# Low weight parts in place of the weights, and two more tile buffers, in a decoder layer on eight cores

## The chip, the cores and the metric

The kernel runs on all 8 cores of one Trainium2 chip. Each core computes 64 of the 512 positions, with all weights, and no core talks to another. The metric is device time in microseconds (us) of the slowest core. Engines: TensorE (PE) for matmuls, VectorE (DVE), ScalarE (ACT), GpSimd (POOL, nearly unused here) and SyncE (SP), whose queue issues every transfer (DMA).

## The reference, cut to what matters

One decoder layer over 512 positions of width 2048, all in float32:

```
proj = x @ w_in                                  # 2048 x 7176: b, c, h, q, k, v, o, gates
y_conv  = b * conv3(c * h)                       # causal, width 3
y_mlstm = sigmoid(o) * head_norm(mlstm(q, k, v, gates))   # 4 heads of 256
x = LayerNorm(alpha * x + concat(y_conv, y_mlstm) @ w_out)
hid = conv3(x @ w_up) + bias                     # 2048 x 11264
x = LayerNorm(alpha * x + (silu(gate) * val) @ w_down)    # 5632 x 2048
```

The kernel reads every weight once per core, 4 bytes each, and computes products to nearly float32 exactness: each weight and each activation is split into a high part (rounded) and a low part (the rest), and a product is high x high + low x high + high x low.

## The kernel before, in words

**Tiles.** The weights, and two forms of a window of the input, come as 212 tiles of 128 x 2048 float32 (1 MiB each), in a fixed order of stages: q (tiles 0 to 7), k (to 15), o (to 23), scores (24 to 27), conv_a (to 39), sums (40 to 43), conv_b (to 51), v (52 to 59), conv_c (60 to 63), out (64 to 79), up (80 to 167), down (168 to 211). A tile is worked in two halves of 1024 columns; half i belongs to tile i // 2, and CC = 120 is the first half of conv_c.

**The work on a half.** ScalarE copies the half of the tile buffer `raw` to `w_hi` in the rounding type (line 294, semaphore half_hi). VectorE subtracts: `w_lo` = `raw` - `w_hi` (line 522, half_lo). TensorE multiplies activations with `w_hi`, then with `w_lo` (line 945, half_done after the last). There are SPLIT = 4 buffers of a half each for `w_hi` and for `w_lo`; ScalarE waits with half i until half i - 4 is multiplied. Around this each engine does the other work of the layer at places of the half's count (`after(i)`): norms, gates, taps, copies out of PSUM.

**Order of the transfers.** SyncE issues in one fixed order: the loads of tiles 0 to 211 with a few others between. A waiting SyncE holds all that stand behind. Before it loads tile n it waits until the last tile that used the same buffer has been subtracted (half_lo of both halves). Three loads stand between the tiles: x_rows (the residual input) ahead of tile 62, the two rows of the first norm (ln_rows) ahead of tile 73, those of the second ahead of tile 112.

**The planner of the buffers** (lines 69 to 79). Buffers are numbered: RAW = 7 that are always there, then EARLY = 4, which lie in room that later holds other things (x_rows lies in that of early buffer 0) and may be used by tiles below EARLY_TO = (61, 70, 48, 63) only, then LATE = 4, which may be used from tile LATE_FROM = 69 on. Each tile takes, of the allowed buffers, the one whose last tile is the oldest. From that come two lists:

```python
EARLY_LAST = [max(m for m in range(EARLY_TO[e]) if SLOT[m] == RAW + e) for e in range(EARLY)]
BEFORE = [max((m for m in range(n) if SLOT[m] == SLOT[n]), default=None) for n in range(N_TILES)]
```

EARLY_LAST is the last tile in each early buffer; in this kernel it comes to 51, 61, 42, 62. BEFORE[n] is the tile that used tile n's buffer before; here it is n - 11 in most places (n - 10 to n - 9 for tiles 53 to 68). x_rows waits for EARLY_LAST[0], ln_rows for the larger of EARLY_LAST[2] and EARLY_LAST[3].

In the profile, line 252 issues a tile, line 260 x_rows, lines 263 and 265 wait for and issue ln_rows.

Of the kernel before, what the change touches and what calls it, by code (L numbers as in the profile page):

```python
# [19 lines left out]
F32 = mybir.dt.float32  # L20
F32R = mybir.dt.float32r
# [5 lines left out]
P = 128  # L27
# [15 lines left out]
TW, HW = 2048, 1024  # L43
# [22 lines left out]

RAW, EARLY, LATE, SPLIT = 7, 4, 4, 4
SLOTS = RAW + EARLY + LATE  # L70
EARLY_TO = (CC // 2 + 1, OUT // 2 + 6, V // 2 - 4, CC // 2 + 3)
LATE_FROM = OUT // 2 + 5
SLOT = []
# [3 lines left out]
EARLY_LAST = [max(m for m in range(EARLY_TO[e]) if SLOT[m] == RAW + e) for e in range(EARLY)]  # L77
USES = [SLOT[1:n + 1].count(SLOT[n]) for n in range(N_TILES)]
BEFORE = [max((m for m in range(n) if SLOT[m] == SLOT[n]), default=None) for n in range(N_TILES)]
# [12 lines left out]


WR = 16512
RA = WR + (RAW - 2) * TW * 4 + SPLIT * 2 * HW * 4
RT = RA + 34816
RB = RT + 2 * TW * 4
RC = RB + 32768
# [3 lines left out]
def build(nc, x_ext_t, x_tok, x_scores, x_sums, w_all, const_in, ln1_rows, ln2_rows, out):  # L102
    ctx = ExitStack()
    with ctx:
        def at(name, shape, offset, dt=F32):
            return nc.alloc_sbuf_tensor_at(name, shape, dt, offset=offset)

        def sem(name):
            return ctx.enter_context(nc.semaphore(name))

        raw_at = [WR + 8192 * i for i in range(RAW - 2)] + [RT, RT + 8192]
        raw_at += [RB + 8192 * i for i in range(EARLY)] + [RA + 8192 * i for i in range(LATE)]
        raw = [at(f"raw{i}", [P, TW], offset) for i, offset in enumerate(raw_at)]
        w_hi = [at(f"w_hi{i}", [P, HW], WR + 8192 * (RAW - 2) + 8192 * i, F32R) for i in range(SPLIT)]
        w_lo = [at(f"w_lo{i}", [P, HW], WR + 8192 * (RAW - 2) + 8192 * i + 4096, F32R) for i in range(SPLIT)]

        qg_hi = at("qg_hi", [P, KD, HT + 8], RA, F32R)
        qg_lo = at("qg_lo", [P, KD, HT + 8], RA + 17408, F32R)
        u_hi = at("u_hi", [P, KD, HT], RA, F32R)
        u_lo = at("u_lo", [P, KD, HT], RA + 16896, F32R)  # L120

# [68 lines left out]
        half_hi, half_lo, half_done = sem("half_hi"), sem("half_lo"), sem("half_done")  # L190
# [38 lines left out]
        @block.sync  # L229
        def _(sp):  # L230
            def tile(n):

                first_s, first_u = S // 2, U // 2
                if first_s <= n < first_s + 4:
                    return x_scores[n - first_s]
                if first_u <= n < first_u + 4:
                    return x_sums[n - first_u]
                return w_all[n - 4 * (n >= first_s) - 4 * (n >= first_u)]

            def load(n):  # L240
                if n == LATE_FROM:
                    sp.wait_ge(half_done, CC)
                if BEFORE[n] is not None:
                    sp.wait_ge(half_lo, 2 * BEFORE[n] + 2)
                if n in (0, N_TILES - 1):

                    end_in = first_in if n == 0 else last_in
                    for part in range(2):
                        cols = slice(HW * part, HW * part + HW)
                        sp.dma_start(raw[SLOT[n]][:, cols], tile(n)[:, cols]).then_inc(end_in[part], 16)  # L250
                else:
                    sp.dma_start(raw[SLOT[n]][:, :], tile(n)).then_inc(raw_in[SLOT[n]], 16)  # L252

            sp.dma_start(ext_raw[:, :, :], x_ext_t).then_inc(ext_in, 16)
            for n in range(N_TILES):
                if n == 2:
                    sp.dma_start(consts[:, :], const_in).then_inc(consts_in, 16)
                if n == CC // 2 + 2:
                    sp.wait_ge(half_lo, 2 * EARLY_LAST[0] + 2)
                    sp.dma_start(x_rows[:, :], x_tok).then_inc(x_in, 16)  # L260
                if n == OUT // 2 + 9:
                    sp.wait_ge(y_turned, 2)
                    sp.wait_ge(half_lo, 2 * max(EARLY_LAST[2:]) + 2)
                    for r in range(2):
                        sp.dma_start(ln_rows[:, r, :], ln1_rows[r].partition_broadcast(OWN)).then_inc(ln_in, 16)
                if n == UP // 2 + 32:
                    sp.wait_ge(res_step, 4)
                    for r in range(2):
                        sp.dma_start(ln_rows[:, r, :], ln2_rows[r].partition_broadcast(OWN)).then_inc(ln_in, 16)
                load(n)  # L270
            for g in range(4):
                sp.wait_ge(out_ready, g + 1)
                sp.dma_start(out[:, 512 * g:512 * g + 512], z[0:OWN, 512 * g:512 * g + 512]).then_inc(stored, 16)
            sp.wait_ge(stored, 16 * 4)
# [242 lines left out]
        @block.vector  # L517
        def _(dve):
            def split(i):
                n, s = i // 2, i % SPLIT  # L520
                dve.wait_ge(half_hi, i + 1)
                dve.tensor_tensor(w_lo[s][:, :], raw[SLOT[n]][:, HW * (i % 2):HW * (i % 2) + HW], w_hi[s][:, :].bitcast(F32),  # L522
                                  ALU.subtract).then_inc(half_lo, 1)

            def split_q(g):
# [315 lines left out]
            for i in range(N_HALVES):  # L841
                split(i)
                after(i)
# [7 lines left out]
            for g in range(4):  # L851
                cols = slice(512 * g, 512 * g + 512)
# [8 lines left out]
        def _(pe):  # L861
# [33 lines left out]
            def ready(i):  # L895

                if i == 0:
                    pe.wait_ge(ext_l, 1)
                if K <= i < O and i % 2 == 0:
                    kt = (i - K) // 2  # L900
                    pe.wait_ge(q_l, kt // 4 + 1)
                    if kt == 1:
                        pe.wait_ge(q_tok, 2)
                    if kt >= 2:
                        pe.wait_ge(k_tok, kt - 1)
                if i == S:
                    pe.wait_ge(k_l, 8)
                    pe.wait_ge(gate_w_l, 1)
                if i == U:
                    pe.wait_ge(p_l, 1)  # L910
                if U + 2 <= i < U + 8:
                    pe.wait_ge(u_l, 2 * (i - U) - 2)
                n = GROUP_OF.get(i)
                if n is None:
                    return
                kind, g, first, _ = GROUPS[n]
                if i == first:
                    if n < 2:
                        pe.wait_ge(k_tok, 7)
                    else:  # L920
                        pe.wait_ge(*group_read(n - 2))
                if V <= i < V + 4:
                    pe.wait_ge(u_l, 4 * (i - V) + 4)
                if i == OUT:
                    pe.wait_ge(ym_l, 8)
                if i == OUT + 4:
                    pe.wait_ge(conv_l, 1)
                if i == OUT + 6:
                    pe.wait_ge(conv_l, 2)
                if UP <= i < UP + 8 and i % 2 == 0:  # L930
                    pe.wait_ge(x1_l, (i - UP) // 2 + 1)
                if DN <= i < DN + DN_HALVES and i % 2 == 0:
                    pe.wait_ge(h_l, (i - DN) // 2 + 1)

            def product(i):
                ready(i)
                hi, lo = w_hi[i % SPLIT], w_lo[i % SPLIT]
                pe.wait_ge(half_hi, i + 1)
                todo = terms(i)
                of_window = S <= i < S + 8 or U <= i < U + 8  # L940

                def multiply(dst, x, w, start, stop):

                    left, right = (w, x) if of_window else (x, w)
                    return pe.matmul(dst, left, right, start=start, stop=stop)  # L945

                for x_hi, x_lo, cols, dst, first, _ in todo:
                    multiply(dst, x_hi, hi[:, cols], first, False)
                    if x_lo is not None:
                        multiply(dst, x_lo, hi[:, cols], False, False)  # L950
                pe.wait_ge(half_lo, i + 1)
                for x_hi, _, cols, dst, _, last in todo:
                    done = multiply(dst, x_hi, lo[:, cols], False, last)
                done.then_inc(half_done, 1)

            def turn_q(g):
# [111 lines left out]
            for i in range(N_HALVES):  # L1068
                product(i)
                after(i)  # L1070
# [100 lines left out]
```

## Time and profile before

| | |
|---|---|
| median of 3 runs | 715.84 us (714.97 to 722.67) |
| span of the profiled execution, slowest core (core 7) | 710.1 us |
| spans of the 8 cores | 699.0 to 710.1 us |
| busy: PE, DVE, ACT | 632.4, 600.5, 522.7 us |
| moved by DMA per core | 227.41 MB, mean 320 GB/s |

The span runs from the first to the last instruction; the profiled execution's whole device time is not among the numbers, so what lies around the span is seen only as the difference to the runs: 4.9 us to the fastest, 5.7 us to the median. Matmuls are pipelined and their ends are modelled. Line numbers are those of the kernel before. In a row of the time line, "x6" means six like instructions merged, and the second number is the length of all of them.

### The profile page before, as it was taken

The page shows a single profiled execution, that of the slowest core. Times are in us where ns is not written, and L with a number is a line of the kernel's source. Part 1 is how long each engine was busy: PE and PEld are TensorE (multiplying, and loading weights), DVE is VectorE, ACT ScalarE, POOL GpSimd, SP SyncE. Part 2 cuts the span into 40 slices and gives each one's busy share as a digit, 9 for nine tenths or more (in the row PEclk, how much of TensorE's full clock was granted, in tenths as well). Part 3 has the DMA queues.
Part 4 walks back from the last instruction along what each step waited for, and adds up shares of the span by engine and source line. Part 5 has one row for each costly group of instructions (what it writes and reads, how often), then busy time and mean ns, then how long its engine had stood idle before and what let it go on. Part 6 is the DMA issues. An engine that isn't in the chain of part 4 may idle for free.

```text
span 710.1 us, 8162 instructions; the slowest of 8 cores (699.0 to 710.1 us)
## 1 busy us (share of the span) xinstructions
PE 632.4 (89%) x3017; PEld 403.7 (57%) x3017; DVE 600.5 (85%) x791; ACT 522.7 (74%) x678; POOL 0.9 (0%) x7
## 2 busy tenths in 40 slices
PE   4799999999999998799898899998999984898773
PEld 2456597579687554455455455555555552665352
DVE  3779955887899998798997989998898997798797
ACT  3789747865887866789685878787788875677672
POOL 0000000000000000000000000000000000000000
PEclk9999999999999999799999999999999999799997
DMA  8999999998899999999999999999999999999941
GB/s 271 339 346 342 343 326 341 340 342 288 275 316 345 282 351 344 346 342 347 320 290 337 337 340 349 339 337 327 347 349 344 336 327 347 347 346 336 328 170 31
DMA packets 31860, 227.41 MB, mean 320 GB/s; under 512 B 3595, under 2 KB 3595, under 8 KB 4619
## 3 DMA queue, kind: packets, MB, share of 16 engines
q1 hardware_dynamic: 31821, 226.89, 95.1%
q8 instruction: 24, 0.39, 0.2%
q14 instruction: 15, 0.12, 0.1%
HBM read 226.35 MB, written 0.52 MB: 320 GB/s over the span
## 4 chain that ended last, share of the span: by engine, by line
DMA 42%; PE 30%; DVE 19%; ACT 6%; issue 2%; SPq 1%; DVEq 0%; ACTq 0%
DMA raw<-w_all 42%; PE ps L945 29%; DVE w_lo L522 12%; ACT w_hi L294 3%; DVE ff L738 1%; SPq L252 1%; ACT x_full L400 1%; DVE z L729 1%; PE ps L971 1%; ACT probs L339 0%; DVE z L856 0%; DVE z L760 0%; DVE z L853 0%; DVE z_stat L762 0%; DVE z L756 0%
## 5 line engine op out<-in xcount | busy, mean ns | idle before, releaser
L522 DVE TENSOR_TENSOR w_lo<-raw,w_hi 128x1024 fp32r<-128x1024 f32 x424 | 499.4, 1220 | 81.8 <-ACT w_hi L294 79.7
L294 ACT ACTIVATE w_hi<-raw 128x1024 fp32r<-128x1024 f32 x424 | 434.7, 1058 | 141.7 <-DMA raw<-w_all 89.2
L945 PE MATMUL ps<-w_hi,x_hi 128*66 128x512 f32 x352 | 140.9, 400 | 4.5 <-ACT w_hi L294 2.4
L945 PE MATMUL ps<-w_hi,x_lo 128*66 128x512 f32 x352 | 139.3, 396 | 0.0
L945 PE MATMUL ps<-w_lo,x_hi 128*66 128x512 f32 x352 | 111.7, 399 | 3.4 <-DVE w_lo L522 3.3
L945 PE MATMUL ps<-w_lo,h_t 128*128 128x512 f32 x176 | 65.9, 458 | 14.9 <-DVE w_lo L522 14.7
L945 PE MATMUL ps<-w_hi,ext_hi 128*68 128x512 f32 x160 | 64.5, 403 | 11.2 <-ACT w_hi L294 11.2
L945 PEld LDWEIGHTS ps<-w_lo,x_hi 128*66 128x66 f32 x352 | 47.5, 138 | 40.5 <-DVE w_lo L522 9.4
L945 PEld LDWEIGHTS ps<-w_hi,x_hi 128*66 128x66 f32 x352 | 48.6, 138 | 37.6 <-issue 5.9
L945 PE MATMUL ps<-w_hi,h_t 128*128 128x512 f32 x176 | 60.8, 429 | 9.5 <-DVE h_t L748 5.9
L945 PEld LDWEIGHTS ps<-w_hi,x_lo 128*66 128x66 f32 x352 | 48.7, 138 | 31.6 <-issue 1.2
L945 PE MATMUL ps<-w_hi,ext_lo 128*68 128x512 f32 x160 | 63.8, 399 | 0.0
L945 PEld LDWEIGHTS ps<-w_lo,h_t 128*128 128x128 f32 x176 | 31.7, 206 | 41.1 <-DVE w_lo L522 37.4
L945 PE MATMUL ps<-w_lo,ext_hi 128*68 128x512 f32 x160 | 51.2, 401 | 3.0 <-DVE w_lo L522 2.7
L945 PEld LDWEIGHTS ps<-w_hi,h_t 128*128 128x128 f32 x176 | 35.4, 207 | 21.9 <-DVE h_t L748 6.3
L945 PEld LDWEIGHTS ps<-w_hi,ext_hi 128*68 128x68 f32 x160 | 22.5, 141 | 25.9 <-issue 10.5
L738 DVE SCALAR_TENSOR_TENSOR ff<-ps,consts,ff 128x64 f32<-128x64 f32 x176 | 35.8, 277 | 0.0
L945 PEld LDWEIGHTS ps<-w_lo,ext_hi 128*68 128x68 f32 x160 | 21.8, 140 | 20.4 <-DVE w_lo L522 6.8
L945 PEld LDWEIGHTS ps<-w_hi,ext_lo 128*68 128x68 f32 x160 | 22.6, 141 | 13.6 <-issue 0.8
L425 ACT ACTIVATE ff<-ps,consts 128x64 f32<-128x64 f32 x88 | 28.0, 397 | 0.0
L945 PE MATMUL ps<-w_hi,y_hi 128*66 128x512 f32 x64 | 25.2, 394 | 0.1
L945 PE MATMUL ps<-w_hi,y_lo 128*66 128x512 f32 x64 | 25.2, 393 | 0.0
(154 smaller groups left out, 521.1 us busy)
## 6 DMA issues: line engine op xcount, KB each, us to landing
raw<-w_all SPq DMA_DIRECT2D x202, 1024.0 KB, 29.3
raw<-x_scores SPq DMA_DIRECT2D x4, 1024.0 KB, 27.7
raw<-x_sums SPq DMA_DIRECT2D x4, 1024.0 KB, 19.6
raw<-w_all SPq DMA_DIRECT2D x4, 512.0 KB, 17.1
ln_rows<-ln_rows SPq DMA_DIRECT2D x4, 512.0 KB, 20.7
consts<-const_in SPq DMA_DIRECT2D x1, 840.0 KB, 12.7
ext_raw<-x_ext_t SPq DMA_DIRECT2D x1, 544.0 KB, 3.8
x_rows<-x_tok SPq DMA_DIRECT2D x1, 528.0 KB
```

What stands on the lines that cost most here:

```text
L252: sp.dma_start(raw[SLOT[n]][:, :], tile(n)).then_inc(raw_in[SLOT[n]], 16)
L294: act.activation(w_hi[s][:, :], raw[SLOT[n]][:, HW * (i % 2):HW * (i % 2) + HW], ACT.Copy).then_inc(half_hi, 1)
L400: act.activation(x1_full[b % 2][:, c, :], ps[:, 4 + b, TOK * c:TOK * c + TOK], ACT.Identity, bias=ln1_c[:, 1, k:k + 1], scale=ln1_c[:, 0, ...
L425: act.activation(ff[p % 2][s][:, c, :], ps[:, hid_bank(p, s), TOK * c + 2:TOK * c + TOK], ACT.Identity, bias=fc[:, t, 3:4], scale=fc[:, t, ...
L522: dve.tensor_tensor(w_lo[s][:, :], raw[SLOT[n]][:, HW * (i % 2):HW * (i % 2) + HW], w_hi[s][:, :].bitcast(F32), ALU.subtract).then_inc(hal ...
L729: dve.tensor_tensor(z[0:OWN, cols], z[0:OWN, cols], ln_rows[:, r, cols], (ALU.mult, ALU.add)[r]).then_inc(res_step, 1)
L738: dve.scalar_tensor_tensor(ff[p % 2][s][:, c, :], ps[:, hid_bank(p, s), TOK * c + 2 - lag:TOK * c + TOK - lag], fc[:, t, 2 - lag:3 - lag], ...
L945: return pe.matmul(dst, left, right, start=start, stop=stop)
L971: last = pe.transpose(ps[:, b + c // 4, TOK * (c % 4):TOK * (c % 4) + TOK], staged[kt % 2][0:TOK, P * c:P * c + P], ident[0:TOK, 0:TOK])
```

## The change

The low part of a half is written back over the same columns of the tile buffer, so `w_lo` gets the buffers' addresses and no room of its own. A tile buffer is thus in use until the matmuls have read the low parts, and SyncE's waits for free buffers go to half_done instead of half_lo. The room of the four old `w_lo` halves (16 KB in each partition) becomes two more tile buffers: RAW goes from 7 to 9. The `w_hi` halves now lie 4096 bytes apart. ScalarE's waits are as before, and so is everything outside these lines.

```diff
-RAW, EARLY, LATE, SPLIT = 7, 4, 4, 4
+RAW, EARLY, LATE, SPLIT = 9, 4, 4, 4
...
-RA = WR + (RAW - 2) * TW * 4 + SPLIT * 2 * HW * 4
+RA = WR + (RAW - 2) * TW * 4 + SPLIT * HW * 4
...
-        w_hi = [at(f"w_hi{i}", [P, HW], WR + 8192 * (RAW - 2) + 8192 * i, F32R) for i in range(SPLIT)]
-        w_lo = [at(f"w_lo{i}", [P, HW], WR + 8192 * (RAW - 2) + 8192 * i + 4096, F32R) for i in range(SPLIT)]
+        w_hi = [at(f"w_hi{i}", [P, HW], WR + 8192 * (RAW - 2) + 4096 * i, F32R) for i in range(SPLIT)]
+        w_lo = [at(f"w_lo{i}", [P, TW], offset, F32R) for i, offset in enumerate(raw_at)]
...
                 if BEFORE[n] is not None:
-                    sp.wait_ge(half_lo, 2 * BEFORE[n] + 2)
+                    sp.wait_ge(half_done, 2 * BEFORE[n] + 2)
...
                 if n == CC // 2 + 2:
-                    sp.wait_ge(half_lo, 2 * EARLY_LAST[0] + 2)
+                    sp.wait_ge(half_done, 2 * EARLY_LAST[0] + 2)
                     sp.dma_start(x_rows[:, :], x_tok).then_inc(x_in, 16)
                 if n == OUT // 2 + 9:
                     sp.wait_ge(y_turned, 2)
-                    sp.wait_ge(half_lo, 2 * max(EARLY_LAST[2:]) + 2)
+                    sp.wait_ge(half_done, 2 * max(EARLY_LAST[2:]) + 2)
...
-                n, s = i // 2, i % SPLIT
+                n, s, cols = i // 2, i % SPLIT, slice(HW * (i % 2), HW * (i % 2) + HW)
                 dve.wait_ge(half_hi, i + 1)
-                dve.tensor_tensor(w_lo[s][:, :], raw[SLOT[n]][:, HW * (i % 2):HW * (i % 2) + HW], w_hi[s][:, :].bitcast(F32),
+                dve.tensor_tensor(w_lo[SLOT[n]][:, cols], raw[SLOT[n]][:, cols], w_hi[s][:, :].bitcast(F32),
                                   ALU.subtract).then_inc(half_lo, 1)
...
-                hi, lo = w_hi[i % SPLIT], w_lo[i % SPLIT]
+                hi, lo, at_lo = w_hi[i % SPLIT], w_lo[SLOT[i // 2]], HW * (i % 2)
...
-                    done = multiply(dst, x_hi, lo[:, cols], False, last)
+                    done = multiply(dst, x_hi, lo[:, at_lo + cols.start:at_lo + cols.stop], False, last)
```

## Rows read from the trace of the kernel before

**Rows 1.** The page: busy tenths in 40 slices; a queue's packets, MB, share.

```profile
PE   4799999999999998799898899998999984898773
DVE  3779955887899998798997989998898997798797
ACT  3789747865887866789685878787788875677672
DMA  8999999998899999999999999999999999999941
...
q1 hardware_dynamic: 31821, 226.89, 95.1%
```

**Rows 2.** Chain of waits in order of time: start us, us, what.

```profile
252.62 28.17 DMA raw<-w_all
...
287.03 0.71 PE ps L1024 x4
...
380.57 34.40 DMA raw<-w_all
...
649.07 29.74 DMA raw<-w_all
...
684.36 14.37 PE ps L945 x50
```

**Rows 3.** Sums by stretch, core 7: us, busy by engine, granted clock, DMA share, GB/s.

```profile
170.00:180.00 10.00, 10.00 (x74) 8.96 (x73) 6.84 (x10) 6.11 (x12) 0.00 (x0) 1.00 0.57 196
180.00:190.00 10.00, 10.00 (x45) 5.96 (x44) 9.55 (x9) 8.59 (x10) 0.00 (x0) 1.00 0.85 280
240.00:250.00 10.00, 10.00 (x45) 5.89 (x44) 9.82 (x12) 7.79 (x9) 0.00 (x0) 1.00 1.01 208
250.00:260.00 10.00, 10.00 (x45) 5.89 (x44) 9.98 (x10) 6.87 (x7) 0.00 (x0) 1.00 1.01 392
280.00:290.00 10.00, 4.38 (x25) 2.89 (x24) 7.54 (x13) 5.59 (x12) 0.00 (x0) 0.74 1.00 347
320.00:330.00 10.00, 10.00 (x48) 6.03 (x47) 9.57 (x16) 8.75 (x12) 0.00 (x0) 1.00 1.01 351
370.00:380.00 10.00, 10.00 (x48) 5.99 (x47) 10.00 (x18) 8.00 (x13) 0.00 (x0) 1.00 0.98 236
380.00:390.00 10.00, 8.46 (x39) 4.66 (x37) 5.35 (x5) 4.52 (x6) 0.00 (x0) 1.00 1.01 396
420.00:480.00 60.00, 56.48 (x255) 32.68 (x255) 55.21 (x87) 48.69 (x70) 0.00 (x0) 1.00 0.99 340
```

**Rows 4.** Sums by stretch, core 6.

```profile
420.00:480.00 60.00, 56.56 (x256) 32.65 (x255) 55.50 (x86) 48.99 (x70) 0.00 (x0) 1.00 1.00 339
```

**Rows 5.** SyncE's waits: us in total, times, longest us.

```profile
SPq L252 <- DVE w_lo L522: 552.0, 194, 13.5
SPq L263 <- DVE w_lo L522: 6.9, 1, 6.9
```

**Rows 6.** The subtraction's durations (ns, min/median/max), and VectorE's time line at 230 us.

```profile
L522 DVE TENSOR_TENSOR w_lo<-raw,w_hi x424: 1187/1220/1228, 9.5 to 696.7; 128x1024 fp32r<-128x1024 f32 x142
230.26 1.22 DVE L648 TENSOR_TENSOR hn<-hn,sig_o 66x1024 f32<-66x1024 f32 x1
```

**Rows 7.** Time line of VectorE, TensorE and SyncE, 170 to 178 us.

```profile
170.41 1.22 DVE L522 TENSOR_TENSOR w_lo<-raw,w_hi 128x1024 fp32r<-128x1024 f32 x1 [0.45 <-ACT w_hi L294]
170.75 0.88 PE L945 MATMUL ps<-p_hi,w_lo 128*128 128x264 f32 x6
176.34 1.13 PE L945 MATMUL ps<-p_hi,w_lo 128*128 128x264 f32 x8
177.49 0.33 SPq L252 DMA_DIRECT2D raw<-w_all  x1
```

**Rows 8.** Time line of SyncE, 198 to 240 us.

```profile
199.47 0.33 SPq L252 DMA_DIRECT2D raw<-w_all  x1
199.84 0.50 SPq L260 DMA_DIRECT2D x_rows<-x_tok  x1
202.71 0.35 SPq L252 DMA_DIRECT2D raw<-w_all  x1
232.70 1.25 SPq L265 DMA_DIRECT2D ln_rows<-ln_rows  x2
```

**Rows 9.** Time line of TensorE around 225 us.

```profile
224.72 0.63 PE L945 MATMUL ps<-w_lo,ext_hi 128*68 128x512 f32 x2
225.19 0.39 PE L945 MATMUL ps<-w_hi,ext_hi 128*68 128x512 f32 x1
```

**Rows 10.** Time line of ScalarE at 226 us.

```profile
226.15 0.30 ACT L356 ACTIVATE h_std<-h_mv,consts 66x4 f32<-66x4 f32 x1 [1.15 <-DVE h_mv L635]
226.36 1.04 ACT L294 ACTIVATE w_hi<-raw 128x1024 fp32r<-128x1024 f32 x1
```

**Rows 11.** Line 252, issues of 170 to 200 us, issue to landing.

```profile
DMA to landing us min/median/max: 4.8/9.0/10.9
```

**Rows 12.** DMA issues of 177.4 to 177.9 us, then 202.6 to 203.1: median us to landing.

```profile
raw<-w_all SPq DMA_DIRECT2D x1, 1024.0 KB, 5.1
...
raw<-w_all SPq DMA_DIRECT2D x1, 1024.0 KB, 13.0
```

## The prediction

> **What bounds the kernel now.** I read the page's forty slices first [rows 1]. The line to see is DMA: it stands at 8 or 9 tenths from the first slice to the 38th, while PE, DVE and ACT change places below it. The queue moves 226.89 MB in the 710.1 us span, 95.1% of the time. Next the chain of waits in order of time [rows 2]: from 252 us on it runs back through transfers of weights again and again, nine pieces of 24 to 34 us between 252 and 679 us, with only short pieces of engines between them, and after the last transfers 14.37 us of matmuls and the final norm. So this is a kernel on its transfers: a microsecond in which the transfer queue stands empty is lost, unless a later stretch can run faster.
>
> Can one? The sums by stretch [rows 3] say hardly. In a long undisturbed stretch of the stream (420 to 480 us) this core gets 340 GB/s and its neighbour, core 6, 339 [rows 4], so one 1.049 MB tile costs 1.0486 MB / 340 GB/s = 3.08 us. DMA is really idle in only one place: 0.57 and 0.85 of two 10 us windows from 170 us, that is 4.3 + 1.5 = 5.8 us. That is where the tile buffers (ten or eleven then) run out, because the loads wait for released buffers: the SyncE queue has 194 waits of line 252 on the subtraction, 552.0 us in all [rows 5]. Most of these cost nothing, since some ten tiles are in flight behind them.
>
> **The change, part by part.** (a) *Subtraction in place.* Same shape, same operands, another address. The nearest rows: the subtraction takes 1187 to 1228 ns over all 424, and a tensor_tensor that already writes over its input takes 1.22 us at the same 1024 columns (gate_heads, line 648) [rows 6]. I take 0 us. Ends: if all 424 took the shortest of these rows or the longest, that is 424 x 33 ns = 14 us less or 424 x 8 ns = 3.4 us more of VectorE's time, nearly all of it beside transfers; what reaches the end of the kernel is nil either way.
>
> (b) *Release by the matmuls instead of the subtraction.* Where PE is the slow engine, ScalarE runs up to four halves ahead of it, so the release comes later by up to two tiles: tile 43's low parts were ready at 170.41 + 1.22 = 171.63 us and its last matmul ended at 176.34 + 1.13 = 177.47, 5.8 us later [rows 7]. That eats the two added buffers almost exactly. By the planner's rule, tile 54 then waits for tile 42 (two older than now) but for its matmuls (end 170.75 + 0.88 = 171.63): it is issued at about 171.6 instead of 177.49 us [rows 7], one tile earlier. So the buffers win back one tile, 3.1 us, of the 5.8 us that are idle, before tile 62; bounds 0 and 5.8.
>
> (c) *The planner's side effect.* Ahead of tile 62 SyncE loads x_rows into the room of the first early buffer, and waits for the last tile that used it, EARLY_LAST[0]. This number is not in the diff but follows from it. Today there are eleven buffers in turn (early buffer 0 is number 7): it holds tiles 7, 18, 29, 40, 51 and would come round again for tile 61, which EARLY_TO bars. So the wait is for tile 51, eleven tiles back; x_rows was issued at 199.84, straight behind tile 61's 199.47 [rows 8], at no cost. With thirteen in turn it is number 9: tiles 9, 22, 35, 48, and, since one early buffer drops out at tile 48, twelve later tile 60. That is below 61 and allowed. EARLY_LAST becomes 60, 61, 37, 62. **SyncE then stops ahead of tile 62 until the matmuls of tile 60, two tiles back, have ended**, and behind the stopped instruction stand x_rows and every later tile load. Nothing else issues loads.
>
> When does that wait end? Tile 60 is the first of stage conv_c; its last two low matmuls start at 224.72 and take 0.63: 225.35 us [rows 9]. The work up to there is not waiting for transfers (tile 62, two later, was taken up at 226.36 without a DMA wait [rows 10]), so this moment stays. Tile 61 has landed by then: loads of this stretch take at most 10.9 us from issue to landing [rows 11], and 199.47 + 10.9 = 210.4; with (b) up to 5.8 us earlier. So the queue is dry from about 205 to 210 until 225, on all cores, as all run one program.
>
> Price: compare the landing of tile 62. Now: issued 202.71, 13.0 us to landing [rows 8, 12]: 215.7. After: 225.35, plus 0.50 for the issue of x_rows [rows 8], then 5.1 us for a tile on an empty queue (tile 54 [rows 12]), plus x_rows ahead of it, 528 of 1024 KB of 3.08 us = 1.6: 225.35 + 0.50 + 5.1 + 1.6 = 232.5. Shift 232.5 - 215.7 = **16.8 us**. The gain of (b) lies ahead of the stop and dies in it. All tiles from 62 on, 150 of 212, then follow at the old pace. Bounds: below, the pace after the gap may pick up. The best undisturbed 10 us window shows 351 GB/s (320 us) against 340 [rows 3]; 150 tiles at 2.99 instead of 3.08 us would give back 150 x 0.09 = 13 us. Against that, windows of 392 to 396 stand only right behind one of 208 or 236 [rows 3], a little after SyncE has issued ln_rows (232.70 [rows 8] the first time). I take half of it as the lower end: 6.5 us back, shift 10. Above, the restart may be as poor as those windows: 10 us at 208 instead of 340 GB/s is 3.9 us, and PE, cold after the pause, may lose some microseconds at the norm that follows (granted 0.74 from 280 us [rows 3]): say 3. Shift up to 24.
>
> (d) *ln_rows ahead of tile 73* waits for tile 62 in both kernels (62 is EARLY_LAST[3]); now it cost SyncE 6.9 us [rows 5] with ten tiles queued. After, tiles 62 to 72 are issued in a burst from 226 on (their buffers are long free), tile 62 is multiplied about 4 us after 232.5, and ten tiles of 3.08 us are still coming: 0 us; bounds 0 and, without that cover, 6.9. (e) The end, from the last landing on, is untouched: 0.
>
> Sum against the profiled execution: 710.1 + 16.8 = 726.9 us of span. The median of the runs is 715.84, 5.7 us over that span (launch and what lies around it); I keep it: 715.8 + 16.8 = 732.6, forecast **732.5 us**.
>
> **Rivals.** *The gap is caught up.* Idle transfer time is no loss if the stream can run faster later. For it: windows at 392 and 396 GB/s [rows 3]; at 396 a tile takes 2.65 us, and 16.8 us are regained in 39 tiles, before LN1's stage is far behind. Then 715.8. Partly: 716 to 722. Against: those windows make up for the one before; core 6 and core 7 together get 679 GB/s in the long stretch [rows 4], and the neighbour has the same gap. Chance 0.10.
> The Trainium skill ("HBM Reference", Specifications (TRN2)) puts a core's share at about 358 GB/s when both cores of a pair stream. By that, as an estimate, a tile takes 2.93 us, the 150 tiles give back 150 x 0.15 = 22 us, and the gap would vanish, which is the whole of this rival: 715.8 or a little less. No long stretch of this trace reaches it (340).
>
> *The buffers win* (the other side: not slower). Place: the dry stretch from 170 us; price: 3.1 to 5.8 us gained, time 710 to 712.7. It decides if x_rows' wait ends before the queue runs dry, that is if tile 60's matmuls end by about 205 us, not 225. For it: every ordinary load waits for a tile 12 or 13 back. Against: that moment is 26 us after today's issue of tile 61, and no transfer can bring it forward, since PE is busy nine tenths from the eighth to the thirteenth slice [rows 1]. Chance 0.04.
>
> *A second dry spell* (worse): with the run-ahead gone, the stop at tile 73, or the cold PE at LN1, makes SyncE late once more: 6.9 us [rows 5] or more on top, 739 to 745. Against: (d). Chance 0.10.
>
> **The numbers.** Forecast, with a shift of 9 to 23 us: 0.76. The range, 724 to 740, leaves out the buffers' win, most of the catching up and part of the second spell, about 0.2. One per cent is 7.2 us, about what measurement can tell from no change. Faster than 708.7: 0.02; within, to 723.0: 0.09 (buffers' win, and most of the catching up with a little of the forecast's lower end); slower: 0.89.
>
> **What would show it.** In the changed kernel's trace: x_rows issued near 225 us instead of 199.84, with a SyncE wait of 25 us or more on line 945 before it; DMA digits near zero in the twelfth or thirteenth slice, and no lower busy share from 170 to 190 us than now; ScalarE's splits of tile 62 and the next waiting for transfers from about 229 us; the subtraction still at 1.22 us; LN1's matmuls some 17 us later than 287 [rows 2], and the same shift at the end. Wrong would be: the queue never dry (then the planner's number was misread), or a shift that shrinks on the way from LN1 to the end (then the stream had room that rows 3 hide).

## The result, and the profile after

The changed kernel is slower: ratio 1.0295 to the kernel before, 95% interval 1.0248 to 1.0342. On the 715.84 us of before that is 737.0 us (733.6 to 740.3); forecast were 732.5 us, 724 to 740. The plain median of its six runs, 740.17 us, holds executions that one die's low clock made longer, so ratios are used throughout. The profiled execution took 731.9 us, with a span of 730.0 us (core 2, the slowest; before 710.1).

The page's slices, PE, DMA and GB/s, answer to [rows 1]:

```profile
PE   4889999999996797789989899999999886797773
DMA  8999999998913999999999999999999999999981
...
GB/s 256 342 344 343 343 325 342 343 339 303 301 67 113 325 281 337 343 338 351 342 333 269 342 344 347 345 344 322 342 344 350 341 322 342 347 347 341 322 303 32
```

The hole is in the twelfth and thirteenth slices: 1 and 3 tenths, 67 and 113 GB/s. In the page before, the DMA row falls below 8 only in its last two slices [rows 1]. SyncE's waits (us in total, times, longest) say who made it; compare [rows 5]:

```profile
SPq L252 <- PE ps L945: 489.0, 174, 10.4
...
SPq L260 <- PE ps L945: 30.7, 1, 30.7
...
SPq L263 <- PE ps L945: 3.9, 1, 3.9
```

Line 260 is x_rows. It waited for nothing before and now stands 30.7 us, once. SyncE's time line (start, length) shows what stands behind it:

```profile
196.89 0.33 SPq L252 DMA_DIRECT2D raw<-w_all  x1
227.95 0.37 SPq L260 DMA_DIRECT2D x_rows<-x_tok  x1
228.36 0.35 SPq L252 DMA_DIRECT2D raw<-w_all  x1
```

Tile 61 at 196.89, then nothing until 227.95. TensorE's time line shows what ended the wait, the last two low matmuls of tile 60 (227.29 + 0.63 = 227.92):

```profile
227.29 0.63 PE L945 MATMUL ps<-w_lo,ext_hi 128*68 128x512 f32 x2
```

Issue to landing of tile 62 (window of 228.3 to 228.6 us), and ScalarE's time line, where the idle time and its releaser stand in brackets:

```profile
raw<-w_all SPq DMA_DIRECT2D x1, 1024.0 KB, 8.8
```

```profile
237.23 2.00 ACT L294 ACTIVATE w_hi<-raw 128x1024 fp32r<-128x1024 f32 x2 [8.22 <-DMA raw<-w_all]
241.68 2.01 ACT L294 ACTIVATE w_hi<-raw 128x1024 fp32r<-128x1024 f32 x2 [2.45 <-DMA raw<-w_all]
```

Tile 62 landed at 237.2; ScalarE, which took it at 226.36 without a wait before [rows 10], sat idle for 8.22 us. Sums by stretch (us, busy by engine, granted clock, DMA share, GB/s), core 2: empty for 20 us, and afterwards the old pace, 345 and 342 GB/s against 340 [rows 3]:

```profile
210.00:230.00 20.00, 20.00 (x152) 17.91 (x150) 19.36 (x35) 14.44 (x16) 0.00 (x0) 1.00 0.00 1
...
420.00:480.00 60.00, 56.38 (x254) 32.23 (x253) 55.22 (x86) 49.03 (x70) 0.00 (x0) 1.00 1.00 345
500.00:560.00 60.00, 56.03 (x253) 32.15 (x252) 54.24 (x80) 47.91 (x67) 0.00 (x0) 1.00 1.01 342
```

And the chain of waits, answering to [rows 2]: the norm's turns at 308.73 instead of 287.03, and the last matmuls at 704.29 instead of 684.36, with the same length of 14.37:

```profile
264.25 38.24 DMA raw<-w_all
...
308.73 0.72 PE ps L1024 x4
...
704.29 14.37 PE ps L945 x50
```

Is the shift kept on the way, or made good? Landing times of three tiles (issue plus landing, from the two traces), mean of the eight cores:

| tile | before, us | after, us | shift, us |
|---|---|---|---|
| 62 (first behind the stop) | 215.1 | 238.0 | 22.9 |
| 80 (first of up) | 278.1 | 300.2 | 22.1 |
| 211 (last) | 689.1 | 711.2 | 22.2 |

From tile 80 to tile 211 the stream took 411 us in both kernels: on the mean, nothing is made good. (The two dies differ: the shift is 19.8, 20.6 and 21.5 us on cores 0 to 3, but 25.9, 23.6 and 22.8 on cores 4 to 7, so the later die drew 3 us nearer on the way.) The slowest core's span moved by 19.9 us, less than the mean, because the core that was last before (core 7) is not the one that is last now.

### The profile page after: what moved, and what is told of

It is laid out like the page before. It is cut to its first block, busy times and chain, and to the rows that moved or that the text cites. A ratio compares the mean times of both kernels' runs of the same rounds, so it can differ in the third digit from the quotient of the medians.

```text
span 730.0 us, 8162 instructions; the slowest of 8 cores (720.0 to 730.0 us)
## 1 busy us (share of the span) xinstructions
PE 637.6 (87%) x3017; PEld 401.9 (55%) x3017; DVE 601.0 (82%) x791; ACT 522.9 (72%) x678; POOL 0.9 (0%) x7
## 4 chain that ended last, share of the span: by engine, by line
DMA 47%; PE 37%; DVE 7%; ACT 5%; issue 2%; SPq 1%; ACTq 0%; DVEq 0%
DMA raw<-w_all 47%; PE ps L945 36%; DVE w_lo L522 3%; ACT w_hi L294 3%; ACT x_full L400 1%; DVE z L729 1%; PE ps L971 1%; ACT hid_tok L417 1%; ACT probs L339 0%; PE ps L1032 0%; SPq L252 0%; DVE z L856 0%; DVE z L853 0%; DVE least L582 0%; PE ps L999 0%
## 5 line engine op out<-in xcount | busy, mean ns | idle before, releaser
L945 PE MATMUL ps<-w_lo,h_t 128*128 128x512 f32 x176 | 64.3, 447 | 16.3 <-DVE w_lo L522 14.8
L945 PE MATMUL ps<-w_hi,h_t 128*128 128x512 f32 x176 | 58.7, 416 | 9.0 <-DVE h_t L748 6.0
L945 PEld LDWEIGHTS ps<-w_lo,h_t 128*128 128x128 f32 x176 | 29.0, 196 | 46.0 <-DVE w_lo L522 43.9
L945 PEld LDWEIGHTS ps<-w_hi,h_t 128*128 128x128 f32 x176 | 33.1, 196 | 21.7 <-DVE h_t L748 6.5
L945 PEld LDWEIGHTS ps<-w_hi,ext_hi 128*68 128x68 f32 x160 | 22.9, 143 | 32.9 <-issue 11.5
L945 PEld LDWEIGHTS ps<-w_lo,ext_hi 128*68 128x68 f32 x160 | 22.2, 143 | 24.0 <-DVE w_lo L522 10.5
L945 PE MATMUL ps<-w_hi,y_hi 128*66 128x512 f32 x64 | 27.2, 424 | 4.8 <-ACT w_hi L294 4.8
L945 PEld LDWEIGHTS ps<-w_hi,ext_lo 128*68 128x68 f32 x160 | 22.9, 143 | 13.8 <-issue 1.2
L945 PE MATMUL ps<-w_hi,y_lo 128*66 128x512 f32 x64 | 27.0, 421 | 0.0
## 6 DMA issues: line engine op xcount, KB each, us to landing
raw<-x_sums SPq DMA_DIRECT2D x4, 1024.0 KB, 22.9
ln_rows<-ln_rows SPq DMA_DIRECT2D x4, 512.0 KB, 32.3
```

## The experiments

Theories: **stop** (x_rows' wait for tile 60 lets the stream run dry, and that is the whole loss) against **release** (the later release of the buffers, or the subtraction in place, slows the stream). All ratios are to the kernel before, from runs beside it.

**One number of the planner** (e1_early_barred):

```diff
-EARLY_TO = (CC // 2 + 1, OUT // 2 + 6, V // 2 - 4, CC // 2 + 3)
+EARLY_TO = (CC // 2, OUT // 2 + 6, V // 2 - 4, CC // 2 + 3)
```

> The changed kernel with one number of the planner lowered: early buffer 0 may be used by tiles below 60 (EARLY_TO[0] = CC // 2) instead of below 61. EARLY_LAST becomes 48, 60, 37, 61, so x_rows waits for a tile 14 back; in-place subtraction, release by the matmuls and nine buffers stay. Theory 'stop' (SyncE's stop at x_rows is the whole loss): x_rows issued near 200 us without a wait, no dry slice after it, and the gain of about one tile in the dry stretch at 170 to 190 us comes through: 3 to 6 us faster than before, ratio 0.992 to 0.996. Rival 'release' (the later release of buffers, or the subtraction in place, slows the stream): ratio stays above 1.01.

Measured: 0.9947 (0.9922 to 0.9971). SyncE's time line:

```profile
200.11 0.33 SPq L252 DMA_DIRECT2D raw<-w_all  x1
200.49 0.42 SPq L260 DMA_DIRECT2D x_rows<-x_tok  x1
```

x_rows goes straight behind tile 61, without a wait. Everything else of the change is in this kernel, and it beats the kernel before. The dry stretch of core 7, to be held against 0.57 and 0.85, mean 0.71, in [rows 3]:

```profile
170.00:190.00 20.00, 20.00 (x125) 15.67 (x124) 16.34 (x20) 14.34 (x20) 0.00 (x0) 1.00 0.84 283
```

Over the eight cores the mean share there rose from 0.68 to 0.85: 3.4 us of 20 less idle, and 0.53% of 714 us are 3.8 us. That is the size of the gain, about one tile, that the stop had swallowed.

**The stop alone, in the kernel before** (e2_stop_alone):

```diff
-                    sp.wait_ge(half_lo, 2 * EARLY_LAST[0] + 2)
+                    sp.wait_ge(half_lo, 2 * (n - 2) + 2)
```

> The kernel before with one wait changed: x_rows waits for the low parts of tile 60 instead of tile 51; own low buffers, release by the subtraction and seven buffers stay. Theory 'stop': SyncE stands until about 224 to 226 us, the stream is dry for some 15 us, ratio 1.025 to 1.035 as in the changed kernel. Rival 'release': ratio 1.00, as nothing of release or buffers changes.

Measured: 1.0323 (1.0278 to 1.0368). Its waits and slices:

```profile
SPq L260 <- DVE w_lo L522: 24.1, 1, 24.1
```

```profile
DMA  8999999996944999999999999999999999999971
```

No part of the change is in this kernel but a wait for a tile two back, and it loses as much as the changed kernel, within the intervals. With the run before it this settles the cause from both sides: the stop taken out of the changed kernel removes the loss, and the stop alone, put into the kernel before, brings it.

**In place and late release, without the two buffers** (e3_seven_in_place):

```diff
-RAW, EARLY, LATE, SPLIT = 9, 4, 4, 4
+RAW, EARLY, LATE, SPLIT = 7, 4, 4, 4
```

> The changed kernel with RAW = 7 instead of 9: in-place subtraction and release by the matmuls, without the two added buffers; EARLY_LAST is 51, 61, 42, 62 as before, so x_rows has no stop. It prices the later release alone. By the trace of before, tile 53 would wait for tile 43's matmuls (177.5) instead of its low parts (171.7), and tiles 61 and 62 about 3 us longer: theory 'stop' expects 2 to 6 us slower than before, ratio 1.003 to 1.008, all from a longer dry stretch at 170 to 190 us. Rival 'release': ratio 1.02 or more.

Measured: 1.0056 (1.0031 to 1.0081). The dry stretch on core 7:

```profile
170.00:190.00 20.00, 20.00 (x121) 15.31 (x120) 16.64 (x20) 14.70 (x21) 0.00 (x0) 1.00 0.58 193
```

The share falls, on the mean of the cores from 0.68 to 0.55: 2.6 us more idle time, and 0.56% are 4.0 us. So the late release costs some 4 us, and with two more buffers that becomes a gain of some 4 (e1): the buffers themselves are worth about 8 us, twice what the release takes. Most of that is seen in this one stretch (share 0.55 in e3 against 0.85 in e1, 6 us of 20).

**The stop moved along the queue** (e4_stop_four_later, e5_stop_eight_later):

```diff
-                if n == CC // 2 + 2:
+                if n == CC // 2 + 6:      # e5: CC // 2 + 10
                     sp.wait_ge(half_done, 2 * EARLY_LAST[0] + 2)
```

> The changed kernel with x_rows and its wait (still for tile 60's matmuls) moved from ahead of tile 62 to ahead of tile 66: four more tiles are in flight when SyncE stops. Theory 'stop': in the changed kernel the next tile landed 9.3 us after the wait's end; the wait ends at the same 227 to 228 us, so tile 66 lands at about 236.5 instead of 227 to 228 in the kernel before: shift 9 us, ratio 1.011 to 1.014, less than half of the changed kernel's 1.0295. Rival 'release': no effect of the place, ratio near 1.03.

> The changed kernel with x_rows and its wait for tile 60's matmuls moved from ahead of tile 62 to ahead of tile 70. Theory 'stop' (the loss is the stream running dry, so it depends on how many tiles are in flight when SyncE stops): tiles 62 to 69 are issued between about 200 and 226 us, the wait ends at 226 to 228 us with several tiles still in flight, nothing runs dry, ratio 0.993 to 1.000, next to the run with the early buffer barred (0.9947). Rival (the wait itself, or x_rows coming late, costs whatever is in flight): at least the 1.012 of the run with four tiles more.

Measured: 1.0124 (1.0085 to 1.0163) and 0.9935 (0.9903 to 0.9966). Their waits at x_rows, first e4, then e5:

```profile
SPq L260 <- PE ps L945: 19.3, 1, 19.3
```

```profile
SPq L260 <- PE ps L945: 2.4, 1, 2.4
```

The same wait for the same tile costs 1.0295 with no tile issued after 61, 1.0124 with four, and nothing with eight. In e4 a wait of 19.3 us makes the kernel some 9 us longer than before.

Against e4's expectation, the added tiles are not in flight all at once: when SyncE stops, about three tiles are on their way in all these kernels (3 in the changed kernel and e2, 3 to 4 in e4, 2 to 3 in e5), and the last of them lands 6 to 9 us later. What the moved stop changes is the moment at which the wait begins, 199 us in the changed kernel, 208 in e4 and 225 in e5 (means of the cores), while it ends at 227 to 230 us in all three. What is left of the wait behind the last landing, 23.3 us in the changed kernel, 15.8 in e2 and 9.9 in e4, is empty stream, and the restart adds some 3. The empty time by the DMA share of 196 to 250 us (54 us, mean of the cores), beside what the timed runs say the stop costs, each to within some 4 us:

| kernel | wait, us | empty stream, us | longer by the runs, us |
|---|---|---|---|
| changed kernel | 31.0 | 25.8 | 25 (1.0295 against 0.9947) |
| e4 | 19.3 | 13.1 | 13 (1.0124 against 0.9947) |
| e5 | 2.4 | 0.8 | none (0.9935 against 0.9947) |
| e2 | 24.1 | 19.4 | 23 (1.0323 against 1) |
| before, e1 | none | 0 | |

So a wait is not the price: the stream's empty time is. (e2's trace is of the fastest of its four runs.)

**x_rows behind three tiles** (e6_x_rows_third):

```diff
                 if n == CC // 2 + 2:
                     sp.wait_ge(half_done, 2 * EARLY_LAST[0] + 2)
+                if n == CC // 2 + 5:
                     sp.dma_start(x_rows[:, :], x_tok).then_inc(x_in, 16)
```

> The changed kernel with the stop where it is, ahead of tile 62, but x_rows itself issued after tiles 62, 63 and 64. It asks why tile 62 took 7.2 to 9.3 us from the wait's end to its landing where 7.2 was forecast. Theory A (x_rows ahead of it, slow on its own, holds it up): tile 62 lands 5 to 6 us after the wait's end, and the whole is 2 to 3 us shorter than the changed kernel at most, ratio 1.025 to 1.030. Theory B (eight cores starting at once): landing stays at 7 us or more after the wait's end, ratio unchanged at 1.03.

Measured: 1.0326 (1.0270 to 1.0382). Tile 62 landed 4.8 to 6.8 us after the wait's end on the eight cores (core 0, from its issue at 229.16: the row below), where the changed kernel took 7.5 to 9.3.

```profile
raw<-w_all SPq DMA_DIRECT2D x1, 1024.0 KB, 6.5
```

Theory A is right about the landing, wrong about the gain: the whole did not become shorter. x_rows passed later: tile 64 landed 4.0 to 6.0 us behind tile 63, and tile 65 5.2 to 5.8 us behind tile 64, where a tile alone takes about 3: 10.2 us for the two on the mean, so x_rows cost some 4 us there.

**What a load of the norm's rows costs** (e7_norm_rows_apart, e8_norm_rows_128). The upper end of the range rested on the poor windows after ln_rows. Both kernels start from e1. In e7 each of the 64 partitions reads a row of its own instead of one shared row; in e8 the shared row goes to all 128 partitions, twice the bytes.

```diff
-    sp.dma_start(ln_rows[:, r, :], ln1_rows[r].partition_broadcast(OWN)).then_inc(ln_in, 16)
+    sp.dma_start(ln_rows[:, r, :], ln1_rows[r]).then_inc(ln_in, 16)                        # e7, input (2, OWN, D)
+    sp.dma_start(ln_rows[:, r, :], ln1_rows[r].partition_broadcast(P)).then_inc(ln_in, 16) # e8, ln_rows [P, 2, D]
```

> The run with the early buffer barred (0.9947 of before), with one thing more: the norm's rows are laid out 64 times in HBM, so that ln_rows is a plain load of 64 different rows each instead of 64 reads of one row. Same bytes, same places in the queue. It asks what the windows of 208 to 300 GB/s behind each ln_rows are, with which the upper end of the range was built. If the reads of one and the same row make them: the windows at 240 to 260 us and at 360 to 380 us come up to about 340 GB/s, 3 to 6 us each, ratio 0.980 to 0.990. If it is only the 64-partition shape or the bytes: no difference, 0.9947.

> The run with the early buffer barred (0.9947 of before), with the norm's rows broadcast to all 128 partitions instead of 64 (the upper 64 are not read): 1 MB more in each of the two places, 2 MB in all. It asks what a load of 64 partitions costs the stream, since the reads of one row were not it. Theory 'bytes': 2 x 1.049 MB at 340 GB/s are 6.2 us more, ratio near 1.003. Theory 'partitions' (a load that covers half of the partitions takes the stream as long as one that covers all, as only a part of the DMA engines or ports works for it): the added half is free, ratio 0.991 to 0.997, and the windows at 240 to 250 and 360 to 380 us come up from 178 to 311 to about 320 GB/s or more, as more bytes pass in the same time.

Measured: e7 0.9931 (0.9901 to 0.9962), e8 0.9914 (0.9888 to 0.9941). Sums by stretch on core 7, first e7, then e8:

```profile
240.00:250.00 10.00, 10.00 (x48) 6.00 (x47) 9.72 (x12) 7.69 (x9) 0.00 (x0) 1.00 1.00 193
250.00:260.00 10.00, 10.00 (x44) 5.87 (x43) 9.96 (x11) 7.63 (x8) 0.00 (x0) 1.00 1.02 370
```

```profile
240.00:250.00 10.00, 10.00 (x48) 6.01 (x47) 9.70 (x12) 7.54 (x8) 0.00 (x0) 1.00 0.96 332
250.00:260.00 10.00, 10.00 (x45) 5.87 (x43) 9.99 (x10) 7.66 (x8) 0.00 (x0) 1.00 0.99 352
```

Reading one row 64 times is not it: e7's window is as poor as that of before. With all 128 partitions the dip is gone, and the 2 MB more are nearly free. By bytes 1.003 was due; the interval ends at 0.994. On the mean of the cores, tiles 70 to 74 with the first norm's rows between them took 19.5 us in e1 (5.2 MB) and 19.1 us in e8 (6.3 MB), tiles 110 to 114 with the second's 18.4 and 19.9: 1.0 us in all for 2.1 MB, where 6.2 us were due by bytes. (Begun at tile 106, where e1 is already slow, the second stretch took 32.7 us in e1 and 32.3 in e8. From tile 80 to 211 e8's profiled execution took 416.4 us against 412.0 in e1's; at least 3 of these 4.4 us lie outside that place and are not explained; the timed runs don't show them.) So a load of 64 partitions holds the stream nearly as long as one of 128. The intervals of e1, e5, e7 and e8 overlap: they all beat the kernel before, and which is best was not told apart.

## The prediction's steps, one by one

The forecast was that SyncE stops ahead of tile 62. The stop came out in its place, with the waiter and the releaser that were named; the step that failed in size is its price, (c), 16.8 us where 22.9 came out. By step:

- **(a) subtraction in place, 0 us.** Right. Its durations (ns, min/median/max), as in [rows 6]:

```profile
L522 DVE TENSOR_TENSOR w_lo<-raw,w_hi x424: 1187/1221/1229, 10.3 to 716.6; 128x1024 fp32r<-128x1024 f32 x142
```

- **(b) release by the matmuls against two buffers, 3.1 us gained, lost in the stop.** Right in size: about 4 us gained in e1. On core 2 tile 54 was issued at 173.44 instead of 179.03, 5.6 us earlier; 5.9 were worked out for core 7. That the later release "eats the two added buffers almost exactly" did not hold, and does not go with the gain of a tile named two sentences on: it took 4.0 us (e3) of about 8.
- **(c) the stop, 16.8 us.** The mechanism held; the term was too small. At tile 62 the shift was 22.9 us on the mean of the cores, 18.5 in e2. Of the 6.1 us that were missing, 1.1 are the restart, 4.4 the end of the wait, and 0.5 the landing in the kernel before (215.7 on core 7, 215.1 on the mean). The restart: 7.2 us from the wait's end to tile 62's landing were forecast, 7.5 to 9.3 measured, mean 8.3. e6 parts it: without x_rows ahead tile 62 landed 5.7 us after the wait's end on the mean, where 5.1 were taken from one tile of one core, so 0.6 us are the tile on the empty queue; x_rows ahead of it adds 2.6, where its issue and its bytes were put at 0.50 + 1.6, so 0.5 us are x_rows. The wait's end: 225.35 came from core 7, which in that execution was the first of the eight (the others 226.1 to 228.0). In the changed kernel's execution it came at 226.2 to 227.9 us on cores 0 to 3, but at 230.6 to 233.5 on cores 4 to 7 (mean of all 229.75; before, 226.6). So 1.2 of the 4.4 us come from taking the first core, and 3.2 from cores 4 to 7 in this one execution. The row of core 7 goes with it: granted clock 0.91 from 120 to 200 us, where the kernel before has 1.00 on this core.

```profile
120.00:200.00 80.00, 79.13 (x456) 58.43 (x455) 65.01 (x101) 56.90 (x89) 0.00 (x0) 0.91 0.92 304
```

  The stop hands PE's delay on to the tiles behind it: the shift at tile 62 is 19.8 us on cores 0 to 3 and 25.9 on cores 4 to 7, and 18.5 in e2, where all cores have 0.98 to 1.00 in that stretch. I took the moment from one core of one execution and put no width on it.
- **(d) ln_rows' stop, 0 us.** Right: 3.9 us of waiting, with ten tiles in flight. (The "ten tiles queued" of the kernel before were six or seven when that stop began, by the landing times of its trace; the sum does not hang on it.)
- **(e) the end, 0.** Right: 14.37 us of matmuls behind the last transfers in both.

The range, 724 to 740, held the result partly by luck. Its upper end, a shift of 24, was built from windows as poor as those behind ln_rows and from a cold PE at the norm; neither added anything after the restart (22.9 us at tile 62, 22.2 at tile 211). What was missing in the sum is mostly the wait's end, which had no width at all.

*The gap is caught up* did not happen: 411 us from tile 80 to tile 211 in both kernels, which is 337 GB/s with the second norm's rows (332 to 338 in all ten kernels). The share of 358 GB/s of the Trainium skill ("HBM Reference", Specifications (TRN2)), with which the gap would have closed, was not held over this way. Single stretches of 60 us behind the second norm's poor windows come above it (364 GB/s on core 2 of e4 from 380 us). *The buffers win* was the wrong side by one number of the planner: e1 is that rival come true (0.9947, forecast 710 to 712.7 us; 715.84 x 0.9947 = 712.0). *A second dry spell* did not come.

## What to carry to other kernels

When a change alters how many buffers a planner deals out, work through every wait that the planner's lists feed, not only the ones in the diff: here "the last user of this room" jumped from eleven tiles back to two, and one wait in a queue cost 25 us (1.0295 against 0.9947) where the change itself gains 4. In a kernel on its transfers, price a wait on the issuing queue by its length less the time that the transfers in flight at its beginning still take, and add the restart: with some three tiles in flight, waits of 31, 19 and 2.4 us left the stream empty for 26, 13 and 1 us and cost 25, 13 and nothing. The hole in this saturated stream was not made good later.

## What the runs showed of the hardware that was not expected

A load into 64 of the 128 partitions, 512 KB of 8 KB rows, takes the stream nearly as long as one into all 128 with twice the bytes (e8: 1.0 us more for 2.1 MB): from 240 to 250 us, windows of 178 to 242 GB/s on cores 0, 3, 5 and 7 in e1 became 315 to 339 in e8. The profile's DMA share stays at 1.00 in the poor windows, so no DMA engine stands idle there; each packet takes longer. The queue's packets, MB and share of 16 engines in that window on core 0, first e1, then e8:

```profile
q1 hardware_dynamic: 259, 1.78, 102.2%
```

```profile
q1 hardware_dynamic: 430, 3.12, 95.5%
```

The mean packet of the window so took 16 x 10 us x 1.022 / 259 = 0.63 us in e1, with 64 partitions, and 0.36 us in e8, with 128. As e7 read 64 different rows and its windows stayed poor, and e8 reads the one row again and its windows are good, the slowness goes with the number of partitions written and not with the row read. What it is behind the engines that the packets wait for, no run shows.
